# Attention steps: exponentials of the next scores ahead of the copies of transposed blocks on ScalarE

**Trace summary.** How to read it: one execution, slowest core, us unless ns; L and a number is a source line. 1 busy time by engine, 2 the same in 40 slices (tenths; PEclk the granted TensorE clock), 3 DMA queues, 4 the chain that set the end, 5 groups by cost and what they waited for, 6 DMA issues and landing times.

```text
span 2091.3 us, 33488 instructions
## 1 busy us (share of the span) xinstructions
PE 2071.8 (99%) x13908; PEld 1819.2 (87%) x13908; DVE 1551.3 (74%) x2345; ACT 1163.3 (56%) x1844; POOL 7.7 (0%) x14
## 2 busy tenths in 40 slices
PE   9999999999999999999999999999999999999998
PEld 8888998889888899998888887988888899788887
DVE  6887878877887776678876567665555787778887
ACT  5556665556455654565557568353333468766555
POOL 0000000000000000000000000000000000000000
PEclk9999999999999999999999999999999999999999
DMA  8665446664566422256652211234444444214442
GB/s 336 247 270 213 170 173 237 246 259 183 221 246 258 162 102 89 96 211 251 252 221 101 84 59 42 101 121 161 161 161 161 176 167 169 93 43 180 181 183 79
DMA packets 51271, 359.09 MB, mean 172 GB/s; under 512 B 5680, under 2 KB 5808, under 8 KB 8496
## 3 DMA queue, kind: packets, MB, share of 16 engines
q1 hardware_dynamic: 49680, 351.30, 44.3%
q10 hardware_dynamic: 1440, 5.65, 0.7%
HBM read 355.88 MB, written 1.05 MB: 171 GB/s over the span
## 4 chain that ended last, share of the span: by engine, by line
PE 85%; DVE 10%; ACT 3%; issue 1%; DMA 0%; SPq 0%; ACTq 0%; DVEq 0%
PE ps L1068 13%; PE ps L1073 7%; PE ps L3123 6%; PE ps L3125 6%; PE ps L3124 6%; DVE wl L405 4%; PE ps L1157 4%; PE ps L1158 4%; PE ps L1159 3%; PE ps L466 2%; PE ps L467 2%; PE ps L468 2%; PE ps L1419 2%; PE ps L1434 2%; PE ps L2786 2%; PE ps L2788 2%
## 5 line engine op out<-in xcount | busy, mean ns | idle before, releaser
L405 DVE TENSOR_TENSOR wl<-ring,wh 128x1024 fp32r<-128x1024 f32 x380 | 447.7, 1221 | 44.2 <-ACT wh L399 43.9
L399 ACT ACTIVATE wh<-ring 128x1024 fp32r<-128x1024 f32 x380 | 379.0, 1049 | 35.1 <-PE ps L486 13.0
L1068 PE MATMUL ps<-xs,wh 128*128 128x512 f32 x1520 | 360.0, 389 | 0.0
L1068 PEld LDWEIGHTS ps<-xs,wh 128*128 128x128 f32 x1520 | 285.3, 188 | 59.2
L1073 PEld LDWEIGHTS ps<-xs,wl 128*128 128x128 f32 x1520 | 194.9, 191 | 7.4
L1073 PE MATMUL ps<-xs,wl 128*128 128x256 f32 x1520 | 197.1, 283 | 0.0
L1157 PE MATMUL ps<-wh,hh 128*128 128x512 f32 x440 | 173.6, 395 | 0.4 <-DVE hl L1315 0.4
L1158 PE MATMUL ps<-wl,hh 128*128 128x512 f32 x440 | 172.4, 392 | 0.0
L1159 PE MATMUL ps<-wh,hl 128*128 128x512 f32 x440 | 171.4, 389 | 0.0
L3123 PE MATMUL ps<-xc,fwh 128*128 128x512 f32 (+1 forms) x384 | 143.0, 372 | 0.7 <-DVE xc L768 0.5
L3124 PE MATMUL ps<-xc,fwl 128*128 128x512 f32 (+1 forms) x384 | 142.6, 371 | 0.0
(11 more groups left out here) (591 smaller groups left out, 4641.0 us busy)
## 6 DMA issues: line engine op xcount, KB each, us to landing
ring<-wstream SPq DMA_DIRECT2D x331, 1024.0 KB, 4.9
cond_ctx<-crow ACTq DMA_DIRECT2D x3, 512.0 KB, 10.6
CN<-consts ACTq DMA_DIRECT2D x1, 1056.0 KB, 9.2
X<-xin SPq DMA_DIRECT2D x4, 256.0 KB, 5.5
ring<-wstream SPq DMA_DIRECT2D x4, 256.0 KB, 5.7
ring<-wstream SPq DMA_DIRECT2D x2, 512.0 KB, 7.6
X<-cin ACTq DMA_DIRECT2D x1, 1024.0 KB, 9.7
out<-X SPq DMA_DIRECT2D x4, 256.0 KB, 2.8
```

The costliest lines, as they stand in the source:

```text
L399: act.activation(parts_of(i)[0], gated_buffer(i) if gated(i) else tile_of(i), ACT.Copy).then_inc(high_part, tiles_done)
L405: dve.tensor_tensor(lo, w, hi.bitcast(F32), ALU.subtract).then_inc(low_part, tiles_done)
L1068: pe.matmul(ps[:, halves_bank(t) + k, :], wh[:, BUF[i0 + 3 * t + k], c, :], x[:, c, :, :].rearrange("p a n -> p (a n)"), start=(c == 0), s ...
```

**Old kernel.**

| what | value |
|---|---|
| time, median of 3 runs | 2094.18 us (2092.77 to 2094.26) |
| profiled execution, span | 2091.3 us |
| TensorE busy | 2071.8 us (99%) |
| VectorE, ScalarE busy | 1551.3 us (74%), 1163.3 us (56%) |
| window 1219 to 1250 us: TensorE, VectorE, ScalarE busy | 30.25, 25.45, 27.55 us |
| window 1250 to 1280 us: the same | 30.00, 24.32, 25.97 us |
| transposes (L1419) waiting for the scaling (L1467), 1215 to 1345 us | 1.6 us in 3 waits |
| the same, 1770 to 1866 us | 0.4 us in 1 wait |
| transposes of two-head steps with bias start at | 1285.31, 1288.84, 1292.37 us |
| the two exponentials of a two-head step | start at 1839.66 and 1840.32 us, 0.69 and 0.70 us |
| granted TensorE clock | 1.00 in these windows |

**Reference program.**

```python
s = jnp.einsum('bhqd,bhkd->bhqk', q, k) * scale + bias
m = s.max(-1)                         # with a sink: max(m, sink)
pr = jnp.exp(s - m[..., None])
den = pr.sum(-1)                      # with a sink: + exp(sink - m)
o = jnp.einsum('bhqk,bhkd->bhqd', pr / den[..., None], v)
```

**Change tried.** In each iteration ScalarE issues the exponentials of step i first, and then the two copies of the transposed blocks of step i-2. Work beside the steps stays at the end of the iteration. Nothing else is touched.

```diff
@@ act_attention
             for i in range(n + 3):
-                j = i - 2
-                if 0 <= j < n:
-                    if j >= 2:
-                        act.wait_ge(valued, base + j - 1)
-                    for h in range(2):
-                        act.wait_ge(transposed, 2 * (base + j) + h + 1)
-                        act.activation(steps[j][0]["pt"][j % 2][:, 512 * h:512 * h + 512], ps[:, 4 + h, :],
-                                       ACT.Copy).then_inc(p_copied, 1)
                 if i < n:
                     A = steps[i][0]
                     G, K = A["G"], 1024 // A["G"]
...
                     if A["sink"]:
                         e = act.activation(es, es, ACT.Exp)
                     e.then_inc(exped, 1)
+                j = i - 2
+                if 0 <= j < n:
+                    if j >= 2:
+                        act.wait_ge(valued, base + j - 1)
+                    for h in range(2):
+                        act.wait_ge(transposed, 2 * (base + j) + h + 1)
+                        act.activation(steps[j][0]["pt"][j % 2][:, 512 * h:512 * h + 512], ps[:, 4 + h, :],
+                                       ACT.Copy).then_inc(p_copied, 1)
                 if i < len(beside):
                     beside[i]()
```

**Predicted.** TensorE was taken to set the pace of the attention steps. Losses of about 4.3, 3.8, 1.4 and 3.5 us, 1 us early and 1 us for side work, minus about 2 us, gave 13 us: 2107 us, between 2100 and 2114 us.

**Effect.** Change in run time: +1.0%.

The kernel with the change takes 2114.43 us (median of 4 runs, 2113.80 to 2115.22) against 2093.47 us: 1.0101 times as long, 95% interval 1.0089 to 1.0113. That is 21 us slower, where 13 us were forecast (2107 us, between 2100 and 2114 us). The profiled executions lie 22.6 us apart (2113.9 against 2091.3 us).

What follows compares the result with a forecast made beforehand.

Steps and rivals of the forecast that it cites:

- The strongest way to the other side: Attention steps: the next iteration's work hides the copies, old waits vanish, about 2092 us; faster 4%, within 0.2% 7%.
- The period: Attention steps: new chain plus one TensorE iteration make two steps; 3.68 us for four heads, 3.43 to 3.71 us for two.
- 1 us for side work: Iterations where ScalarE has side work behind the copies: a loss of 1 us.
- the credit of 2 us for old waits: Attention steps: TensorE's old waits for VectorE, about 2 us, were subtracted from the loss.
- One us: First stage, the four early steps: a loss of some 1 us.

**Why the forecast had the mechanism right and the size too small.**

**The main cause.** TensorE's transposes of one step wait until ScalarE has copied those of the step before out of the same two PSUM banks. The change put these copies behind the exponentials of a later step, and those need VectorE's maxima of scores that TensorE has only just written. From the end of the scores to the next free banks it now takes maxima, exponentials and copies in a row: at one four-head step the transposes at 1245.13 us are followed by the maxima at 1245.24, the exponentials at 1246.50, the copies at 1248.31 and the next transposes at 1249.46 us, 4.33 us where TensorE alone needs 2.95 us. The transposes wait 20.4 us for copies over the whole kernel, where they had waited 2.6 us for VectorE; the kernel is 21 us slower (2114.4 against 2093.5 us), and 22.6 us in the profiled executions. The waits of the transposes grew by 17.8 us, the greater part of that, and some 3 us more are clock. Three runs bear it out. With the changed order and nothing but a finer wait for these copies, each bank's transposes for their own copy, the kernel took 2107.6 us. With the order of before and the copies tied to the maxima but not to the exponentials it took 2097.9 us, and inside the stages an iteration was as long as before: the exponentials in the chain are what makes it longer than an iteration. With the old order in the first stage and at both ends of the others it took 2107.2 us.

The Trainium skill, in PSUM — Partial Sum Buffer, Engine vs sequencer instructions, says that ScalarE's queue is strictly first in, first out. The trace agrees: ScalarE sat idle for 1.42 us until 1246.50 us with the exponentials at the head of its queue, while the transposed blocks behind them were being finished (the last at 1246.22 us).

**The strongest way to the other side.** The forecast gave a small chance to a time of about 2092 us, if the next iteration's work hid the copies. It hides them only when the exponentials are not in front of them, as the run with the extra wait for the maxima shows.

**The period.** The forecast took the chain (4.4 us with four heads, 3.9 us with two) and one iteration of TensorE together as the time of two steps, 3.68 us for each four-head step. The traces have intervals of 4.33 and 2.95 us in turn, mean 3.64 us. The two traces differ by 4.35 us over the first six intervals of the middle stage (4.3 us were forecast), 3.59 us over the seven next (3.8 us), 2.63 us over the eight with a bias (1.4 us, and 1 us for side work) and 3.13 us over twelve in the last stage (3.5 us); together 13.7 us, for 14 us in the forecast. That part of the sum held. The one interval that stands out, 5.79 us for 4.13 us before, is side work: VectorE's low half of a weight tile waited 2.25 us for ScalarE's high half, which now came behind the copies, and the maxima stood behind it.

**What failed, first: the ends of the stages.** The sum multiplied the loss of a full iteration by a number of steps (6 of the 8 four-head steps, 14 of the last 16) and had no term for the first and last iterations. But a stage begins with an iteration that has no product with the values, and ends with one that has no scores. An interval in which TensorE waits takes the full length of the chain, about 3.8 us with two heads where ScalarE has no side work. Inside the last stage it takes the place of 3.41 us, at these places of 2.47 us: 3.85 for 2.47 us at the beginning of the last stage, 3.77 for 2.47 us before its end, 3.84 for 2.47 us before the end of the middle stage. With the intervals left over, that is 4.1 us that were in no term. The run with the old order at the ends moved these intervals back to 2.47 and 2.42 us in the last stage; at the beginning half of it turned up again in the next interval (4.81 for 4.11 us), so not all of it can be had without giving the order back altogether.

**Second: the credit of 2 us for old waits.** The forecast took off the waits for VectorE's scaling. The periods had been worked out from intervals that did not contain them (2.96, 3.41 and 3.53 us). They stood at five other places, and at each a longer wait for the copies took their place: 2.12 us for 0.65 us before the second transposes of the first stage, 2.33 for 0.75 and 1.72 for 0.35 us before the second and the last but one of the middle stage, 2.19 for 0.53 us at the side work in it, and 1.66 for 0.35 us near the end of the last stage. One of them in the kernel before:

```profile
1857.48 1.06 PE L1419 MATMUL ps<-CN,att_pb 128*128 128x128 f32 x8 [0.35 <-DVE att_pb L1467]
```

These five places hold 10.0 of the 20.4 us of waiting, so nothing was given back.

**Third: the first stage and the clock.** One us was forecast for its four steps. The run with the change in this stage alone shows 1.39 us in its trace: one wait of 2.13 us before the second transposes, where 0.65 us had been waited before. In the profiled run of the full change the stage lost 2.97 us, because TensorE's granted clock fell to 0.70 between 255 and 260 us, to its 1.2 GHz level for a part of that, after the same wait. So 1.6 us of the profiled difference are clock. How much of this is in the median is open: with the finer wait the clock held at this place in the profiled run (1.00, a wait of 1.73 us), and the full change was profiled in one execution only.

The sum now: 13.7 us inside the stages, 4.1 us at their ends, 1.4 us in the first stage and 1.6 us of clock in it make 20.8 us, which is what the stages differ by in the two profiles. The forecast had 13 us for the same: 0.3 us more inside the stages, nothing for the ends, 0.4 us less for the first stage, nothing for the clock, and 2 us taken off.

**What stays open.** The profiled executions also differ by 1.8 us outside the changed code. Of it 1.4 us lie between the first and the middle stage, where TensorE's granted clock fell once before (0.66 between 730 and 735 us) and twice after (0.85 and 0.80 between 705 and 715 us, 0.66 between 735 and 740 us). Each of the four other kernels, whose code is the same there, lost clock in this stretch too. Three of them had one such fall and take 967.0 us from stage to stage, as the kernel before does; the one with the finer wait lost twice as much (0.59 and 0.72 between 705 and 715 us) and takes 968.5 us, as the kernel after does. So this difference varies between kernels and is no effect of the waits that is shown. Why the clock falls there, and why in some executions twice, was not tried, and so it is open how much of it is in the medians.

**What to carry to other kernels.**

When an engine's instructions are put in another order, write down for each instruction that moves back which buffer it frees and who waits for that buffer, and then the whole chain that now stands in front of it. A copy that frees a bank belongs ahead of work whose inputs are younger than its own. When the chain is longer than an iteration, do not stop at the steady period: count the first and last iterations of each stage apart, where the engine that hides it has the least to do.

**Hardware behaviour that was not expected.**

The same wait does not always cost the same. TensorE waited 2.12 us in one execution and 2.13 us in another at the same place; in the first its granted clock then fell (0.96 and 0.70 in the next two windows of 5 us) and eight transposes took 1.67 us, in the second it stayed at 1.00 and they took 1.09 us. With the finer wait the clock held there but fell to 0.80 and 0.86 between 1290 and 1300 us, and cost one interval 1.5 us. Nor do many shorter waits bring the clock down: the transposes waited twelve times between 1234 and 1312 us, for 0.24 to 2.33 us, and the granted clock stayed at 1.00. In all six kernels the granted clock fell somewhere between 705 and 740 us. The falls between 705 and 715 us came with TensorE busy for 5.00 of 5 us in their windows and in the one ahead; those from 730 us on came behind a wait of 0.6 us. The Trainium skill, in TensorE: Matmul & The Clock Gate, A second HAM failure mode: psum-queue depth-cycling, describes TensorE pausing briefly between groups while it cycles through PSUM banks, and its clock then going back and forth between 4/8 and 8/8. The trace does not agree for the middle stage, with its twelve waits at 1.00; the falls at 255 us and, with the finer wait, at 1290 us stand behind such pauses, but the pair of executions shows that the pause alone does not decide it.
